# Eight DeltaNet fronts as two chains of four, and the first inversion after them

## The chip, the cores and the metric

The kernel runs on one core of a Trainium2 chip. Its time is the device time of one execution in microseconds (us). The kernel before took 3258.01 us, the median of three runs (3256.56 to 3263.23). The trace used here is of one more execution, which took 3252.63 us; its span, from the first instruction to the last, is 3250.8 us.

Engines are named as the profile names them: PE is TensorE (PEld its weight loads), DVE is VectorE, ACT is ScalarE, POOL is GpSimd, SP issues the transfers.

## The reference

A decoder trunk of two layers over 256 tokens of width 1024, one sequence. Each layer has three causal mixers on one input projection (RWKV-7, gated DeltaNet, a sparse attention), a cross-attention over 256 memory tokens, and a feed-forward part (dense in layer 0, eight experts in layer 1). The change touches the gated DeltaNet alone, eight heads of 128:

```python
q = l2norm(q.reshape(B, T, H, Dh)) * Dh ** -0.5
k = l2norm(k.reshape(B, T, H, Dh))
g = jnp.cumsum(to_chunks(g[..., None])[..., 0], axis=-1)
decay = jnp.exp(jnp.where(incl, g[..., :, None] - g[..., None, :], -jnp.inf))
kb = k * beta
Lmat = jnp.where(strict, jnp.einsum('bhnid,bhnjd->bhnij', kb, k) * decay, 0.0)
...
sol = lax.linalg.triangular_solve(Lmat + jnp.eye(C, dtype=jnp.float32), rhs,
                                  left_side=True, lower=True, unit_diagonal=True)
A_intra = jnp.where(incl, jnp.einsum('bhnid,bhnjd->bhnij', q, k) * decay, 0.0)
def step(S, inp): ...      # v_new, o_c and the next state of each chunk
```

The kernel uses chunks of 128 tokens (two per head), and in the place of the triangular solve it builds the inverse of the unit triangular matrix of each chunk, by doubling: seven levels, from blocks of 1 to blocks of 64.

## The kernel before

Each engine runs a program of its own, written out by hand; semaphores order the engines among themselves, and nothing reorders instructions on PE, DVE or ACT but the Python generators that wrote them. The DeltaNet stage stands in `gdn(l)`, once for each of three engines (PE, ACT and DVE), and runs once in each layer. It has three kinds of work.

A **front** (`front_gd`) prepares one head. PE broadcasts the head's gate row over the partitions (L879, L880) and sums the squares of q and k (L882). DVE takes the squares (L2171, L2173), adds the epsilon and makes the decay differences (L2176, L2181, L2183). ACT forms the inverse norms and the decay (L1599 to L1610). DVE scales q and k (L2187 to L2195). PE multiplies k by k and q (L887) and transposes k and v (L570). DVE multiplies by the decay and masks (L2201 to L2206). ACT moves the transposed tiles out of PSUM (L1615, L1617). A front writes temporaries in a buffer set: there are two, each with its SBUF areas and its PSUM banks.

An **inversion** (`invert` on PE, `inverted` on ACT and DVE) takes two sets of two heads, four matrices each. A level is eight matmuls with the triangular matrices (L654) and eight transposes (L570), a mask on DVE for each set (L1973), the copy of the transposes by ACT (L1405), eight matmuls (L670), and an addition on DVE for each set (L1983).

The **recurrence** (`recur_gd`) of four heads is a chain of small steps over two chunks (L928 to L951 on PE).

The order is set by the helper `beside(main, side)`: the main generator is written out up to its next `yield`, then the side generator up to its next, and so on. A front yields three times, an inversion twice in a level. Before the change:

- heads 0 and 2 run as one chain in the first buffer set, beside heads 1 and 3 as another chain in the second set: two **rounds** of two fronts;
- the first inversion (heads 0 to 3) runs in PSUM banks 2 to 5, with the fronts of heads 4 to 7 beside it, one after the other in the first buffer set;
- the second inversion (heads 4 to 7) runs with the first recurrence beside it, then the second recurrence alone.

The second buffer set lies on memory and banks of the inversion, so its fronts can't run while an inversion does:

```python
gX, gYm = [gX1, view(arena, ab_at, 4, P)], [gYm1, view(arena, ab_at + 512, 4, P)]
gt_b = view(arena, inv_at, 10, T)
kq_b, dec_b = view(arena, ab_at, TT, 2, P), view(arena, ab_at + 512, TT, P)
GD_BUFS = [(gt, kq, dec, (0, 1, 1, 6)), (gt_b, kq_b, dec_b, (2, 3, 4, 5))]
```

Of the kernel before, what the change touches and what calls it, by code (L numbers as in the profile page):

```python
# [143 lines left out]
def build(nc, x, mem, consts, params, w_in, w2, a2, v1, v2, w_uq, w_uk, w_uv, w_qI, w_mix, xa_q, xa_kv, xa_o,  # L144
          ff_g, ff_u, ff_d, router, me_g, me_u, me_d, final_norm, v_first, out):
    ctx = ExitStack()
    with ctx:
# [25 lines left out]
        def view(buf, start, *shape):  # L173
            v = buf[:, start:start + math.prod(shape)]
            names = "abcd"[:len(shape)]
            if len(shape) > 1:
                v = v.rearrange(f"p ({' '.join(names)}) -> p {' '.join(names)}", **dict(zip(names, shape)))
            return v

        def area(*shape):  # L180
            nonlocal at
            v = view(arena, at, *shape)
            at += math.prod(shape)
            assert at <= MIXF
            return v
# [42 lines left out]
        gNT, gXT, gAT = area(8, TT, P), area(8, TT, P), area(8, TT, P)  # L228
# [6 lines left out]
        gX, gYm = [gX1, view(arena, ab_at, 4, P)], [gYm1, view(arena, ab_at + 512, 4, P)]  # L235
# [5 lines left out]
        GD_BUFS = [(gt, kq, dec, (0, 1, 1, 6)), (gt_b, kq_b, dec_b, (2, 3, 4, 5))]  # L241

        def heads2(a, i):

            return a[:, 2 * i:2 * i + 2].rearrange("p a b c -> p (a b) c")
# [49 lines left out]
        def C(name, a=0, b=None):  # L295
            lo, w = CCOL[name]
            return cs[:, lo + a:lo + (w if b is None else b)]
# [17 lines left out]
        def beside(main, side, per=1, turns=None):  # L315


            n = 0
            for _ in main or ():
                for _ in range(per):  # L320
                    if side is not None and (turns is None or n < turns):
                        next(side, None)
                        n += 1
            if side is not None and turns is None:
                for _ in side:
                    pass
# [235 lines left out]
        def _(pe):  # L562
# [311 lines left out]
            def front_gd(heads, bufs):  # L874

                gt, kq, dec, (b_bc, b_ss, b_kk, b_tr) = bufs
                for h in heads:
                    sel = C("ident")[0:8, h:h + 1].to_broadcast([8, P])
                    mm(bk(b_bc, 0, T), sel, g8[0:8, :], start=True, stop=True)  # L879
                    mm(bk(b_bc, T, T), sel, b8[0:8, :], start=True, stop=True).then_inc(S["gd_bc"], 1)  # L880
                    pe.wait_ge(S["gd_sq"], c.need("gd_sq"))
                    mm(bk(b_ss), C("ones"), gt[:, 0:2, :], start=True, stop=True).then_inc(S["gd_ss"], 1)  # L882
                    yield
                    yield
                    pe.wait_ge(S["gd_fm"], c.need("gd_fm"))
                    for t in range(TT):
                        m = mm(bk(b_kk, 256 * t, 256), gt[:, 3, t * P:(t + 1) * P], kq[:, t], start=True, stop=True)  # L887
                        if t:
                            m.then_inc(S["gd_kk"], 1)
                    tr(bk(b_tr, 0, P), gt[:, 3, 0:P])  # L890
                    for t in range(TT):
                        m = tr(bk(b_tr, (1 + t) * P, P), qkv[:, 16 + h, t * P:(t + 1) * P])
                        if t:
                            m.then_inc(S["gd_tr"], 1)
                    yield

                    pe.wait_ge(S["gd_N"], c.need("gd_N"))
                    pe.wait_ge(S["gd_tm"], c.need("gd_tm"))

            def gdn(l):  # L900
                pe.wait_ge(S["gd_g"], c.need("gd_g"))
                pe.wait_ge(S["gd_ab"], c.need("gd_ab"))
                for t in range(TT):
                    release(tr(bk(4, 16 * t, 8), g8[0:8, t * P:(t + 1) * P]))
                    m = tr(bk(4, 16 * t + 8, 8), b8[0:8, t * P:(t + 1) * P])
                    if t:
                        m.then_inc(S["gd_gT"], 1)
                pe.wait_ge(S["rkv_ready"], c.need("rkv_ready"))
                second = front_gd(range(4, 8), GD_BUFS[0])
                beside(front_gd((0, 2), GD_BUFS[0]), front_gd((1, 3), GD_BUFS[1]))  # L910
                beside(invert(7, [(heads2(gNT, i), heads2(gXT, i), gX[i], gYm[i]) for i in range(2)]), second, 1)
                beside(invert(7, [(heads2(gNT, 2 + i), heads2(gXT, 2 + i), gX[i], gYm[i]) for i in range(2)]), recur_gd(0))
                beside(recur_gd(1), None)
                gate = gates_beside(side_slot, 4)
                for i in range(4):
                    pe.wait_ge(S["gt_sq"], c.need("gt_sq"))
                    mm(bk(2), C("ones"), gt[:, 0:2, :], start=True, stop=True).then_inc(S["gt_ss"], 1)

                    for _ in range(4):
                        next(gate)  # L920
                pe.wait_ge(S["gn_y"], c.need("gn_y"))
# [436 lines left out]
        def _(act):  # L1358
# [40 lines left out]
            def inverted(levels, sets):  # L1399

                for b in range(levels + 1):
                    for i, xtv in enumerate(sets if b else ()):
                        act.wait_ge(S["inv_T"], c.need("inv_T"))
                        act.wait_ge(*c.last())
                        sc.activation(xtv, bk4(4 + i), ACT.Copy).then_inc(*c.inc("inv_XT"))  # L1405
                    if b < levels:
                        if b or levels == LEVELS:
                            yield 0
                        yield 1
# [219 lines left out]

            def gdn(l):  # L1630
                sc.preload_act_table_set("natural_log_exp_and_others")
                second = front_gd(range(4, 8), GD_BUFS[0])
                beside(front_gd((0, 2), GD_BUFS[0]), front_gd((1, 3), GD_BUFS[1]))
                beside(inverted(7, [heads2(gXT, i) for i in range(2)]), second, 1)
                beside(inverted(7, [heads2(gXT, 2 + i) for i in range(2)]), recur_gd(0))
                beside(recur_gd(1), None)
                gate = side_gates(gate_gd, 2)
                for i in range(4):
                    act.wait_ge(S["gt_ms"], c.need("gt_ms"))
                    act.wait_ge(*c.last())  # L1640
                    sc.activation(gt[:, 4:6, :], gt[:, 2:4, :], ACT.Ln).then_inc(*c.inc("act_step"))
                    act.wait_ge(*c.last())
                    sc.activation(gt[:, 6:8, :], gt[:, 4:6, :], ACT.Exp, scale=-0.5).then_inc(*c.inc("gt_sd"))
                    for _ in range(4):
                        next(gate)
                gates(gate_gd)
# [258 lines left out]
        def _(dve):  # L1905
# [304 lines left out]
            def gdn(l):  # L2210
                dve.wait_ge(S["rkv_ready"], c.need("rkv_ready", 2))
                dve.wait_ge(S["gd_gT"], c.need("gd_gT"))
                v.tensor_copy(gbt, bk(4, 0, 32).rearrange("p (a b) -> p a b", a=2)).then_inc(*c.inc("dve_step"))
                dve.wait_ge(*c.last())
                t2 = lambda ap: ap.rearrange("p (a b) -> p a b", a=2)
                second = front_gd(range(4, 8), GD_BUFS[0])
                beside(front_gd((0, 2), GD_BUFS[0]), front_gd((1, 3), GD_BUFS[1]))
                beside(inverted(7, [(gX[i], gYm[i]) for i in range(2)]), second, 1)
                beside(inverted(7, [(gX[i], gYm[i]) for i in range(2)]), recur_gd(0))
                beside(recur_gd(1), None)  # L2220
                dve.wait_ge(S["gr_Of"], c.need("gr_Of", 4))
                for i in range(4):
                    o = branch[:, 2 * i:2 * i + 2, :]
                    v.tensor_tensor(gt[:, 0:2, :], o, o, ALU.mult).then_inc(*c.inc("gt_sq"))
                    dve.wait_ge(*c.last())
                    dve.wait_ge(S["gt_ss"], c.need("gt_ss"))
                    v.tensor_scalar(gt[:, 2:4, :], t2(bk(2)), 1.0 / P, EPS, ALU.mult, ALU.add).then_inc(*c.inc("gt_ms"))
                    dve.wait_ge(*c.last())
                    dve.wait_ge(S["gt_sd"], c.need("gt_sd"))
                    v.scalar_tensor_tensor(o, o, pc(l, "gdn_norm"), gt[:, 6:8, :], ALU.mult, ALU.mult).then_inc(*c.inc("gn_y" if i == 3 else "dve_step"))  # L2230
                    dve.wait_ge(*c.last())
                gated(gate_gd, False, False)
# [397 lines left out]
```

## Time and profile before

| | us |
|---|---|
| median of three runs | 3258.01 (3256.56 to 3263.23) |
| profiled execution | 3252.63 |
| its span | 3250.8 |
| layer 0, first round, second round of two fronts | 18.57, 17.24 |
| layer 0, first inversion with four fronts | 56.25 |
| layer 1, first round, second round of two fronts | 17.68, 18.53 |
| layer 1, first inversion with four fronts | 56.35 |

A round is counted from the start of its first L2171 on DVE to the start of the next round's; the last one to the end of its last L2206. The first inversion is counted from there to the start of the second inversion's transposes on PE. PEclk is the share of TensorE's full speed (2.4 GHz) that was granted; 0.5 is the lower of its two levels (1.2 GHz). Idle time in square brackets is that of the engine just before the instruction, with what it waited for behind the arrow.

### The profile page before, as it was taken

To read this page: it belongs to the slowest core of one execution; us is meant where nothing else is said; L and a number is where in the kernel's file an instruction comes from. 1 tells how busy PE (TensorE), PEld (TensorE's weight loads), DVE (VectorE), ACT (ScalarE), POOL (GpSimd) and SP (SyncE) were. 2 spreads that over 40 slices of the span, in tenths; PEclk is the share of its full clock that TensorE was granted. 3 is DMA by queue.
4 is the path that set the end of the run, shared out by engine and by line. 5 is a ranking of instruction groups with operands and counts; after the bars stand their busy time and mean duration, and the time that the engine had idled before them with its cause. 6 is when DMAs were issued, how large, how long until landed. Compare 5 with 4: busy or idle time off the path is not lost.

```text
span 3250.8 us, 62339 instructions
## 1 busy us (share of the span) xinstructions
PE 2753.5 (85%) x27223; PEld 2345.3 (72%) x27242; DVE 1932.0 (59%) x2377; ACT 1422.7 (44%) x1840; POOL 296.7 (9%) x116
## 2 busy tenths in 40 slices
PE   6889896889887989789886889887888888888887
PEld 5768783777754768577774778565878778788776
DVE  2346675732313552456666623215989899899896
ACT  2222323322313331322223222324878788788785
POOL 0000000000000000000000000000332332323322
PEclk9999997999999999999997999998999999999999
DMA  5310111023334543310110024225999999999995
GB/s 186 123 39 27 41 43 36 1 59 114 100 117 154 197 149 114 92 51 15 40 52 14 1 85 130 84 91 209 382 350 360 355 366 363 355 366 359 359 366 194
DMA packets 304015, 531.25 MB, mean 163 GB/s; under 512 B 18528, under 2 KB 145760, under 8 KB 303360
## 3 DMA queue, kind: packets, MB, share of 16 engines
q1 hardware_dynamic: 303600, 526.22, 46.9%
q8 instruction: 215, 3.52, 0.4%
q10 hardware_dynamic: 144, 1.05, 0.1%
q14 instruction: 56, 0.46, 0.0%
HBM read 525.14 MB, written 2.10 MB: 162 GB/s over the span
## 4 chain that ended last, share of the span: by engine, by line
PE 61%; DVE 20%; ACT 11%; issue 7%; DMA 0%; DVEq 0%; ACTq 0%; SPq 0%
PE bank L609 11%; PE bank L689 8%; DVE arena L2481 7%; PE bank L1231 5%; PE bank L1248 4%; PE bank L1131 4%; PE bank L570 4%; PE bank L1090 4%; ACT arena L1772 4%; PE bank L654 3%; PE bank L670 3%; PE bank L627 2%; PE bank L1275 2%; PE bank L1147 2%; DVE yacc L2489 2%
## 5 line engine op out<-in xcount | busy, mean ns | idle before, releaser
L2481 DVE TENSOR_TENSOR arena<-ring,arena 128x2048 bf16<-128x2048 f32 x336 | 813.9, 2441 | 88.7 <-ACT arena L1772 88.7
L1772 ACT ACTIVATE arena<-ring 128x2048 bf16<-128x2048 f32 x336 | 630.6, 1907 | 0.0
L1353 POOL TENSOR_TENSOR arena<-yacc,arena 128x512 bf16<-128x512 f32 x112 | 296.5, 2647 | 2921.8 <-ACT arena L1795 2921.8
L1231 PE MATMUL bank<-arena 128*128 128x0 bf16 x10752 | 491.3, 209 | 42.9 <-DVE arena L2481 32.7
L1231 PEld LDWEIGHTS bank<-arena 128*128 128x128 bf16 x10752 | 481.2, 100 | 48.7 <-DVE arena L2481 35.6
L689 PE MATMUL bank<-feat,ring 128*128 128x256 f32 x1536 | 388.5, 396 | 54.8 <-ACT ring L1389 46.3
L689 PEld LDWEIGHTS bank<-feat,ring 128*128 128x128 f32 x1536 | 291.2, 198 | 127.3 <-issue 57.8
L570 PE MATMUL bank<-cs,arena 128*128 128x128 f32 (+1 forms) x968 | 160.3, 298 | 133.1 <-DVE arena L1926 51.8
L609 PE MATMUL bank<-feat,ring 128*128 128x256 f32 x1216 | 265.4, 381 | 5.6 <-issue 5.6
L1248 PEld LDWEIGHTS bank<-arena 128*128 128x128 bf16 x5376 | 257.3, 102 | 16.2 <-issue 11.1
L1248 PE MATMUL bank<-arena 128*128 128x0 bf16 x5376 | 262.4, 213 | 1.1 <-DVE arena L2481 1.1
L609 PEld LDWEIGHTS bank<-feat,ring 128*128 128x128 f32 x1216 | 231.9, 191 | 38.8 <-issue 7.1
L570 PEld LDWEIGHTS bank<-cs,arena 128*128 128x128 f32 (+1 forms) x968 | 121.6, 153 | 154.8 <-issue 61.9
L1405 ACT ACTIVATE arena<-bank 128x512 f32<-128x512 f32 x152 | 90.8, 597 | 199.8 <-PE bank L570 196.9
L1973 DVE TENSOR_TENSOR arena<-bank,cs 128x512 f32<-128x512 f32 x152 | 105.1, 691 | 99.7 <-PE bank L654 68.8
L670 PE MATMUL bank<-arena 128*128 128x128 f32 x1024 | 129.9, 281 | 15.6 <-DVE arena L1973 11.6
L670 PEld LDWEIGHTS bank<-arena 128*128 128x128 f32 x1024 | 124.9, 195 | 22.2 <-issue 16.3
L1396 ACT ACTIVATE arena<-bank 128x256 f32<-128x256 f32 x132 | 50.3, 381 | 203.9 <-PE bank L609 137.4
L1131 PE MATMUL bank<-arena 128*128 128x256 bf16 x1056 | 118.8, 275 | 10.2 <-DVE arena L2378 10.2
L1131 PEld LDWEIGHTS bank<-arena 128*128 128x128 bf16 x1056 | 104.1, 99 | 25.5 <-issue 10.6
L1795 ACT ACTIVATE arena<-yacc 128x512 bf16<-128x512 f32 x112 | 70.6, 631 | 107.2 <-DVE yacc L2489 107.2
L1787 ACT ACTIVATE yacc<-bank 128x512 f32<-128x512 f32 x112 | 66.6, 595 | 81.8 <-PE bank L1231 81.8
(338 smaller groups left out, 3566.8 us busy)
## 6 DMA issues: line engine op xcount, KB each, us to landing
ring<-in_moe_w_gate SPq DMA_DIRECT2D x112, 1024.0 KB, 6.9
ring<-in_moe_w_up SPq DMA_DIRECT2D x112, 1024.0 KB, 6.5
ring<-in_moe_w_down SPq DMA_DIRECT2D x112, 1024.0 KB, 6.9
ring<-in_w_in SPq DMA_DIRECT2D x76, 1024.0 KB, 5.2
ring<-in_xa_w_kv SPq DMA_DIRECT2D x16, 1024.0 KB, 5.3
ring<-in_ffn_w_gate SPq DMA_DIRECT2D x11, 1024.0 KB, 5.4
ring<-in_ffn_w_up SPq DMA_DIRECT2D x11, 1024.0 KB, 5.4
ring<-in_ffn_w_down SPq DMA_DIRECT2D x11, 1024.0 KB, 6.3
```

Source lines behind the costliest of these rows:

```text
L570: return tr_(o, i_, C("ident")[0:i_.shape[0], 0:i_.shape[0]])
L609: m = mm(o, w[:, k, j * P:(j + 1) * P], src[:, k, :], start=k == 0, stop=k == kt - 1)
L670: m = mm(bk(2 + i, k * P, P), xtv[:, k, :], yv[:, k, :], start=True, stop=True)
L689: m = mm(o, w[:, k, j * P:(j + 1) * P], feat[:, k, :], start=k == 0, stop=k == KT - 1)
L1090: m = mm(bk(4 + 2 * h + t), src[:, 4 * half + k, t * P:(t + 1) * P], w[:, k, :], start=half == 0 and k == 0, stop=half == 1 and k == 3)
L1131: m = mm(bk(b, col, T), w[wi][:, k, j * P:(j + 1) * P], feat_parts[xi][:, k, :], start=n == 0 and k == 0, stop=n == 2 and k == KT - 1)
L1231: m = mm(o, w[k // 4][wi][:, k % 4, col:col + P], xg[:, e % 2, xi, k, :].shape_from_register(width[e % 2]), start=i == 0 and k == 0, stop= ...
L1248: m = mm(o, w[wi][:, j, d * P:(d + 1) * P], act_parts[xi][:, 2 * (pair % 4) + j, :].shape_from_register(width[e % 2]), start=f == 0 and h ...
L1353: nc.gpsimd.tensor_tensor(act_parts[1][:, pair, :], sil[:, q % 4], act_parts[0][:, pair, :], ALU.subtract).then_inc(S["mo_al"], 1)
L1772: sc.activation(w_parts[b][0], ring[:, b * FFN_SLOT:(b + 1) * FFN_SLOT], ACT.Copy).then_inc(S["w_hi"], 1)
L1973: v.tensor_tensor(yv, bk4(2 + i), b4(C("level", P * b, P * b + P)), ALU.mult).then_inc(*c.inc("inv_Ym" if b else "dve_step"))
L2481: v.tensor_tensor(w_parts[b][1], ring[:, b * FFN_SLOT:(b + 1) * FFN_SLOT], w_parts[b][0], ALU.subtract).then_inc(S["w_lo"], 1)
```

## The change

In each of the three engines' programs the same lines change. All eight fronts are written as two chains of four, the even heads in the first buffer set and the odd heads in the second. The first inversion follows with nothing beside it. The fronts, the inversion and the recurrence themselves, their buffers and their semaphores stay as they are, and so does everything after.

```diff
-                second = front_gd(range(4, 8), GD_BUFS[0])
-                beside(front_gd((0, 2), GD_BUFS[0]), front_gd((1, 3), GD_BUFS[1]))
-                beside(invert(7, [(heads2(gNT, i), heads2(gXT, i), gX[i], gYm[i]) for i in range(2)]), second, 1)
+                beside(front_gd((0, 2, 4, 6), GD_BUFS[0]), front_gd((1, 3, 5, 7), GD_BUFS[1]))
+                beside(invert(7, [(heads2(gNT, i), heads2(gXT, i), gX[i], gYm[i]) for i in range(2)]), None)
                 beside(invert(7, [(heads2(gNT, 2 + i), heads2(gXT, 2 + i), gX[i], gYm[i]) for i in range(2)]), recur_gd(0))
                 beside(recur_gd(1), None)
```

The changed file is shorter, so its lines on DVE's part stand up to three lower: L2171 becomes L2169, L1973 becomes L1971, L1983 becomes L1981.

On PE, what follows the last product of the second round (L887) before the change. L570 x8 are the first transposes of the inversion, L879 to L882 the front of head 4, L654 the inversion's first level of products:

```order
L887 MATMUL bank<-arena 128x256 x2
L570 MATMUL bank<-cs,arena 128x128
L570 MATMUL bank<-cs,ring 128x128 x2
L570 MATMUL bank<-cs,arena 128x128 x8
L879 MATMUL bank<-arena,cs 128x256
L880 MATMUL bank<-arena,cs 128x256
L882 MATMUL bank<-arena,cs 128x512
L654 MATMUL bank<-arena 128x128 x4
L570 MATMUL bank<-cs,arena 128x128 x4
```

The same place on PE after the change; the two groups L879 to L882 are heads 4 and 5:

```order
L887 MATMUL bank<-arena 128x256 x2
L570 MATMUL bank<-cs,arena 128x128
L570 MATMUL bank<-cs,ring 128x128 x2
L879 MATMUL bank<-arena,cs 128x256
L880 MATMUL bank<-arena,cs 128x256
L882 MATMUL bank<-arena,cs 128x512
L879 MATMUL bank<-arena,cs 128x256
L880 MATMUL bank<-arena,cs 128x256
L882 MATMUL bank<-arena,cs 128x512
L887 MATMUL bank<-arena 128x256 x2
```

The transposes L570 x8 and the inversion behind them now come after two more such rounds.

On DVE, the first level of the inversion before the change: between L1976 of level 0 and L1983 of level 1 stands the front of head 4 (L2171 to L2206):

```order
L1976 TENSOR_TENSOR arena<-cs,arena 128x512
L2171 TENSOR_TENSOR arena<-ring 128x256
L2173 TENSOR_TENSOR arena<-ring 128x256
L2176 TENSOR_SCALAR arena<-bank 128x512
L2181 TENSOR_SCALAR arena<-bank,arena 128x128 x2
L2183 TENSOR_SCALAR small<-arena,bank 128x1
L2187 TENSOR_TENSOR arena<-ring,arena 128x256
L2189 SCALAR_TENSOR_TENSOR arena<-ring,arena 128x2x128
L2191 TENSOR_TENSOR arena<-arena,bank 128x2x128
L2193 TENSOR_TENSOR arena<-arena 128x256
L2195 TENSOR_TENSOR arena<-arena 128x256
L1973 TENSOR_TENSOR arena<-bank,cs 128x512 x2
```

The same place on DVE after the change, from the last mask of level 0:

```order
L1971 TENSOR_TENSOR arena<-bank,cs 128x512
L1974 TENSOR_TENSOR arena<-cs,arena 128x512
L1971 TENSOR_TENSOR arena<-bank,cs 128x512 x2
L1981 TENSOR_TENSOR arena<-bank,arena 128x512 x2
```

The inversion's own instructions now follow each other; the front's eleven lines stand ahead of the inversion, each beside the same line of another head.

## Rows read from the trace of the kernel before

**Rows 1.** The page: span, busy time by engine, the chain that ended last.

```profile
span 3250.8 us, 62339 instructions
PE 2753.5 (85%) x27223; PEld 2345.3 (72%) x27242; DVE 1932.0 (59%) x2377; ACT 1422.7 (44%) x1840; POOL 296.7 (9%) x116
...
PE 61%; DVE 20%; ACT 11%; issue 7%; DMA 0%; DVEq 0%; ACTq 0%; SPq 0%
```

**Rows 2.** Windows: stretch, its length, busy us (x instructions) by engine, granted clock, DMA.

```profile
core 0: us, PE busy (x) PEld busy (x) DVE busy (x) ACT busy (x) POOL busy (x), PEclk, DMA share, GB/s
526.94:545.51 18.57, 12.31 (x26) 6.72 (x26) 12.25 (x28) 5.65 (x13) 0.00 (x0) 0.52 0.06 20
545.51:562.75 17.24, 9.78 (x23) 5.16 (x22) 12.25 (x28) 6.03 (x14) 0.00 (x0) 0.60 0.00 0
562.75:619.00 56.25, 46.50 (x308) 38.97 (x309) 43.85 (x84) 20.43 (x42) 0.00 (x0) 0.94 0.00 1
...
644.00:662.27 18.27, 18.27 (x159) 17.91 (x157) 10.74 (x16) 4.78 (x8) 0.00 (x0) 1.00 0.01 2
1724.20:1741.88 17.68, 11.40 (x26) 6.11 (x26) 12.26 (x29) 5.97 (x14) 0.00 (x0) 0.57 0.06 20
1741.88:1760.41 18.53, 11.20 (x22) 5.88 (x22) 12.24 (x28) 5.71 (x14) 0.00 (x0) 0.54 0.00 0
1760.41:1816.76 56.35, 46.73 (x308) 39.17 (x308) 43.85 (x84) 20.43 (x42) 0.00 (x0) 0.94 0.00 1
```

**Rows 3.** Timeline of DVE, second round of layer 0: start, us, instruction, idle before.

```profile
545.51 0.42 DVE L2171 TENSOR_TENSOR arena<-ring 128x256 f32<-128x256 f32 x1
...
547.68 0.69 DVE L2176 TENSOR_SCALAR arena<-bank 128x512 f32<-128x512 f32 x1 [1.29 <-PE bank L882]
...
552.56 0.69 DVE L2176 TENSOR_SCALAR arena<-bank 128x512 f32<-128x512 f32 x1 [2.24 <-PE bank L882]
...
554.31 0.42 DVE L2187 TENSOR_TENSOR arena<-ring,arena 128x256 f32<-128x256 f32 x1
...
561.13 0.69 DVE L2201 TENSOR_TENSOR arena<-bank,arena 128x512 f32<-128x512 f32 x1 [0.63 <-PE bank L887]
```

**Rows 4.** Timeline of ACT, the same round.

```profile
549.07 0.63 ACT L1605 ACTIVATE arena<-arena 128x512 f32<-128x512 f32 x1
```

**Rows 5.** Timeline of PE, the same round.

```profile
546.45 1.12 PE L882 MATMUL bank<-arena,cs 128*128 128x512 f32 x2 [0.78 <-DVE arena L2173]
...
550.38 2.08 PE L882 MATMUL bank<-arena,cs 128*128 128x512 f32 x2 [1.44 <-DVE arena L2173]
556.62 2.07 PE L887 MATMUL bank<-arena 128*128 128x256 f32 x4 [4.17 <-DVE arena L2195]
```

**Rows 6.** Windows around the change of the granted clock in that round.

```profile
539.00:544.00 5.00, 4.65 (x14) 3.69 (x14) 4.10 (x10) 0.75 (x2) 0.00 (x0) 0.50 0.00 0
544.00:548.00 4.00, 3.22 (x10) 1.64 (x10) 2.57 (x6) 1.14 (x3) 0.00 (x0) 0.90 0.00 0
548.00:562.00 14.00, 8.07 (x19) 4.39 (x18) 10.37 (x25) 5.18 (x12) 0.00 (x0) 0.51 0.00 1
```

**Rows 7.** Timeline of PE: an RWKV inversion alone, its transposes and third level.

```profile
403.06 1.10 PE L570 MATMUL bank<-cs,arena 128*128 128x128 f32 x8 [0.98 <-ACT arena L1405]
...
410.90 1.16 PE L654 MATMUL bank<-yacc,arena 128*128 128x128 f32 x8 [0.24 <-DVE yacc L1983]
```

**Rows 8.** Timeline of PE: start and end of the DeltaNet's first inversion in layer 0.

```profile
563.00 1.07 PE L570 MATMUL bank<-cs,arena 128*128 128x128 f32 x8 [1.32 <-DVE arena L2206]
...
616.73 0.66 PE L570 MATMUL bank<-cs,arena 128*128 128x128 f32 x4
...
619.00 1.09 PE L570 MATMUL bank<-cs,arena 128*128 128x128 f32 x8 [0.69 <-ACT arena L1405]
```

**Rows 9.** Timeline of PE: the last level of its second inversion, alone by then.

```profile
657.60 1.16 PE L654 MATMUL bank<-arena 128*128 128x128 f32 x8
...
662.27 0.66 PE L570 MATMUL bank<-cs,arena 128*128 128x128 f32 x4
```

More of the change, by code:

```diff
@@ L1631, in gdn @@
                 sc.preload_act_table_set("natural_log_exp_and_others")
-                second = front_gd(range(4, 8), GD_BUFS[0])
-                beside(front_gd((0, 2), GD_BUFS[0]), front_gd((1, 3), GD_BUFS[1]))
-                beside(inverted(7, [heads2(gXT, i) for i in range(2)]), second, 1)
+                beside(front_gd((0, 2, 4, 6), GD_BUFS[0]), front_gd((1, 3, 5, 7), GD_BUFS[1]))
+                beside(inverted(7, [heads2(gXT, i) for i in range(2)]), None)
                 beside(inverted(7, [heads2(gXT, 2 + i) for i in range(2)]), recur_gd(0))
@@ L2215, in gdn @@
                 t2 = lambda ap: ap.rearrange("p (a b) -> p a b", a=2)
-                second = front_gd(range(4, 8), GD_BUFS[0])
-                beside(front_gd((0, 2), GD_BUFS[0]), front_gd((1, 3), GD_BUFS[1]))
-                beside(inverted(7, [(gX[i], gYm[i]) for i in range(2)]), second, 1)
+                beside(front_gd((0, 2, 4, 6), GD_BUFS[0]), front_gd((1, 3, 5, 7), GD_BUFS[1]))
+                beside(inverted(7, [(gX[i], gYm[i]) for i in range(2)]), None)
                 beside(inverted(7, [(gX[i], gYm[i]) for i in range(2)]), recur_gd(0))
```

## The prediction

> **What bounds the kernel now.** I read the page first, then the time windows over the DeltaNet stage, then the timelines of DVE and PE inside it. The page says that the chain which ended last runs over PE for 61% of the span, over DVE for 20%, and over transfers for 0% [rows 1]. So a stage in which PE and DVE hand work to each other is paid in full unless something else on those two engines fills it, and no transfer stands behind it that could swallow a shift.
>
> The windows cut the stage into its parts [rows 2]. The reader should compare two things there: the length of a part, and how much of it PE and DVE are busy. A round of two fronts takes 17.24 to 18.57 us, in which DVE is busy for 12.25 and PE for 9.78 to 12.31 at a granted clock of 0.52 to 0.60: neither engine is full, the round is a chain of hand-overs. The first inversion with its four fronts takes 56.25 us in layer 0 and 56.35 in layer 1; DVE is busy for 43.85 of them and PE for 46.50 at a clock of 0.94. There the fronts fill the inversion's pauses and the inversion the fronts'. That is the stretch which the change takes apart.
>
> The DVE timeline shows where a round's time goes [rows 3]: three waits for PE, 1.29 and 2.24 us for the sums of squares (L882) and 0.63 for the products (L887), 4.16 in all. The other 13.08 of the 17.24 us DVE works, its short gaps between instructions included. A round is therefore 13.08 us plus its three waits, and the waits follow the clock: L882 lasts 1.12 us at the high clock and 2.08 at the low one [rows 5], which is the difference between the waits of 1.29 and 2.24.
>
> **The change, part by part.** No instruction is added or dropped, no transfer and no queue of SP or POOL is touched. Per layer three terms change.
>
> *Two more rounds.* Heads 4 to 7 now run as two rounds in the order of the first two; what stands between the second and the third round on each engine is what stands between the first and the second. Four rounds are measured: 18.57, 17.24, 17.68 and 18.53 us [rows 2], mean 18.0. Two cost 36.0 us; from the shortest and the longest, 34.5 to 37.1.
>
> *The inversion alone.* The trace has no DeltaNet inversion of seven levels with nothing beside it, but all its pieces. From the end of the last front to the transposes: 563.00 - 562.75 = 0.25 us [rows 2, 8]. From the transposes to the start of level 2: an RWKV inversion of the same tile shapes took 410.90 - 403.06 = 7.84 us with a little other DVE work beside it [rows 7]. Levels 2 to 6 are five levels; the last level of the second inversion, whose recurrence had ended, took 662.27 - 657.60 = 4.67 us [rows 9], with PE busy all the time at a clock of 1.00 [rows 2], so five take 23.35. The tail, from the last transposes to the next inversion, took 619.00 - 616.73 = 2.27 us [rows 8]. Sum: 0.25 + 7.84 + 23.35 + 2.27 = 33.7 us.
>
> The clock at its start is the unsure part. It could be saved some: without the RWKV work on DVE the first piece may be shorter by about 0.8 us (my estimate from the two kinds of level). It could cost more: if a whole level ran at the low clock, PE's 4.67 us of work in it would take 9.3, so +4.7. I take 0, since in both layers the transposes before the change ran at the high clock (1.07 us for eight at 563.00 [rows 8], 1.10 in the RWKV inversion [rows 7]), and the new inversion goes on without the fronts' pauses.
>
> *The stretch that goes.* 56.25 us in layer 0 and 56.35 in layer 1, 56.3 on average.
>
> Per layer: 36.0 + 33.7 - 56.3 = +13.4 us, for two layers +26.8. The second inversion, the recurrences and all that follows start from the same state and move by that much. The profiled execution took 3252.63 us, so its like would take 3279.4; the median of the runs lies 5.4 us above it, and 3258.01 + 26.8 gives 3285.
>
> Put otherwise: heads 4 to 7 cost only 56.3 - 33.7 = 22.6 us beside the inversion, and 36.0 as rounds of their own.
>
> **A rule on the clock.** In the round of layer 0, PE had worked 4.65 of 5.00 us at a clock of 0.50 when the clock rose to 0.90; then came 14 us in which it worked 8.07, at 0.51 again, with a pause of 4.17 us inside [rows 5, 6]. The Trainium skill, page "TensorE: Matmul & The Clock Gate", section "HAM oscillation — how this bites in real kernels", says that a PE which works in bursts with long pauses falls back to its slow clock in each pause and pays the ramp again at each burst. This case's trace agrees (0.51). By that rule the added rounds run as the old ones do, at 18.0 each; without it, at the clock of the stretch that they come from (0.94), it is the second rival below.
>
> **The rivals.**
>
> *First: the rounds shrink to DVE's own work (not slower).* With four heads in each chain there is more ready work about; if DVE took it in its three waits, a round would last 13.08 us, and a layer would change by 26.2 + 33.7 - 56.3 = +3.6 us, two layers by +7, and with the first piece 0.8 shorter +5.6: 3264, within 0.2%. It decides for "not slower" as soon as a round takes under about 13 us; for "faster" a round would have to take under (56.3 - 33.7) / 2 = 11.3, less than the 12.25 that DVE is busy in it. For it speaks only that PE and DVE each have idle time in a round. Against it: at 552.56 DVE ends a wait of 2.24 us for L882 of one chain, and only later, at 554.31, starts L2187 of the other chain [rows 3], whose input ACT had ready at 549.70 [rows 4]. DVE sat idle with ready work behind the waiting instruction, because that stands later in its order, and the order inside a round does not change. The Trainium skill, page "TensorE: Matmul & The Clock Gate", section "Architectural detail: the array is 16× 32×32, not 1× 128×128", says the same: ACT and DVE take their queues strictly in order. The trace agrees (the 2.24 us).
>
> *Second: the clock stays high through four rounds.* Then both L882 waits are 1.29 and the wait for L887 goes: 13.08 + 2.58 = 15.7 us. A layer changes by 31.3 + 33.7 - 56.3 = +8.7, two by +17.4: 3275. For it speaks that the clock does rise for some 4 us in a round [rows 6]; against it, that all four rounds measured fall back (0.52 to 0.60).
>
> *Third: the inversion starts at the low clock.* It comes straight out of rounds at that clock. With one level at half speed a layer gains 4.7 us more, and with rounds of 18.57 it is 37.1 + 38.4 - 56.3 = +19.2; two layers +38: 3296.
>
> *Fourth: the change does not do what it says,* in that the third round would wait for something that the first inversion used to free. The two chains use the buffer sets and banks they had, and the inversion that shares the second set now comes later than all of them; I see nothing that could wait. It would make it slower still.
>
> **How the numbers follow.** Forecast (rounds at 17.2 to 18.6 us, the inversion near 33.7 or 0.8 below): 0.76; by the shortest and the longest rounds that is +22 to +29, and with the scatter of the runs its own range is 3278 to 3292. Clock high: 0.09. Low clock at the inversion's start: 0.10. Rounds at DVE's own work: 0.04. Fourth: 0.01. The runs of one kernel scatter from 1.5 below to 5.2 above the median. The range 3272 to 3298 takes in the second and third rivals and leaves out the first. A measurement of this kernel can tell about 0.2% (6.5 us) from no change. Slower by more: the forecast, the second to the fourth rival, 0.95 after a little is left for a mistake in the pieces; within 0.2%: 0.04; faster: 0.01, since only rounds shorter than DVE's work would do it.
>
> **What would show it.** In the profile after: four rounds in each layer, the third and fourth of 17 to 18.6 us with DVE busy 12.25 of them and a clock of 0.5 to 0.6; each with waits of DVE on L882 and L887 as in [rows 3]; then an inversion of 32 to 35 us at steady levels of 4.67 us with PE full, and a second inversion as long as before. The stage's granted clock over the fronts and the first inversion should be lower than before. The prediction is wrong if a third or fourth round takes under 15 us or over 20, if a level of the lone inversion takes over 5.5 us, or if a stage after the DeltaNet shifts by other than the +13 us of its layer.

## The result, and the profile after

The changed kernel takes 3292.79 us, the median of four runs (3288.77 to 3293.77), against 3259.49 us for four runs of before (3256.56 to 3263.23): a ratio of 1.0104, interval 1.0092 to 1.0116. It is slower by 33 us; 3285 was forecast, in a range of 3272 to 3298. The profiled execution took 3292.59 us, its span is 3290.8 us.

The page of after, its first lines. Instruction counts are the same; PE's busy time grew by 29 us, DVE's did not:

```profile
span 3290.8 us, 62339 instructions
## 1 busy us (share of the span) xinstructions
PE 2782.7 (85%) x27223; PEld 2365.4 (72%) x27242; DVE 1932.2 (59%) x2377; ACT 1424.1 (43%) x1840; POOL 296.6 (9%) x116
```

PE does the same products, but more of them at the low clock, where each lasts longer. The windows of after, cut as in [rows 2], show where: four rounds of two fronts, then the lone inversion, first in layer 0, then in layer 1 (length, busy us by engine, granted clock, DMA):

```profile
534.97:552.97 18.00, 11.39 (x26) 6.10 (x26) 12.25 (x28) 5.97 (x14) 0.00 (x0) 0.57 0.06 20
552.97:571.19 18.22, 12.30 (x25) 6.84 (x26) 12.25 (x28) 5.73 (x14) 0.00 (x0) 0.53 0.00 0
571.19:589.41 18.22, 13.12 (x29) 6.71 (x27) 12.24 (x28) 6.10 (x15) 0.00 (x0) 0.54 0.00 0
589.41:606.65 17.24, 10.05 (x22) 5.59 (x22) 12.24 (x28) 5.99 (x14) 0.00 (x0) 0.60 0.00 0
606.65:640.79 34.14, 31.77 (x256) 30.54 (x256) 19.37 (x28) 8.37 (x14) 0.00 (x0) 0.95 0.00 1
...
1788.78:1807.00 18.22, 12.31 (x26) 6.84 (x26) 12.25 (x29) 5.66 (x13) 0.00 (x0) 0.53 0.00 0
1807.00:1824.24 17.24, 9.65 (x24) 5.19 (x22) 12.25 (x28) 6.04 (x14) 0.00 (x0) 0.60 0.00 0
1824.24:1858.66 34.42, 32.04 (x257) 30.82 (x257) 19.37 (x28) 8.37 (x14) 0.00 (x0) 0.95 0.00 1
```

The third and fourth rounds take 18.22 + 17.24 = 35.5 us in either layer, and look like the first two: DVE 12.25 us busy, a clock of 0.53 to 0.60. The inversion takes 34.14 and 34.42 us. Together they replace 56.25 and 56.35.

The timeline of DVE in the third round has the three waits of [rows 3] again, now with both sums at the low clock (L2174 and L2199 are the old L2176 and L2201):

```profile
574.32 0.69 DVE L2174 TENSOR_SCALAR arena<-bank 128x512 f32<-128x512 f32 x1 [2.24 <-PE bank L882]
...
579.19 0.69 DVE L2174 TENSOR_SCALAR arena<-bank 128x512 f32<-128x512 f32 x1 [2.24 <-PE bank L882]
...
587.77 0.69 DVE L2199 TENSOR_TENSOR arena<-bank,arena 128x512 f32<-128x512 f32 x1 [0.63 <-PE bank L887]
```

2.24 + 2.24 + 0.63 + 13.1 of DVE's own work is the round of 18.22.

The timeline of PE at the start of the lone inversion answers to [rows 7 to 9]:

```profile
606.90 1.06 PE L570 MATMUL bank<-cs,arena 128*128 128x128 f32 x8 [1.47 <-DVE arena L2204]
609.11 2.08 PE L654 MATMUL bank<-arena 128*128 128x128 f32 x8 [1.14 <-DVE arena L1974]
...
611.83 1.13 PE L654 MATMUL bank<-arena 128*128 128x128 f32 x8
...
615.14 1.16 PE L654 MATMUL bank<-arena 128*128 128x128 f32 x8
...
619.81 1.16 PE L654 MATMUL bank<-arena 128*128 128x128 f32 x8
...
640.79 1.09 PE L570 MATMUL bank<-cs,arena 128*128 128x128 f32 x8 [0.69 <-ACT arena L1404]
```

Level 1 still starts at the low clock (2.08 us for eight products, 1.16 later). Level 2 starts 8.24 us after the transposes in layer 0 and 8.52 in layer 1 (1824.49 to 1833.01); from there a level takes 4.67. The RWKV inversion before the change, of which the prediction took its 7.84 us, had the same two groups of products at the high clock:

```profile
405.33 1.16 PE L654 MATMUL bank<-yacc,arena 128*128 128x128 f32 x8 [1.17 <-DVE yacc L1976]
...
406.78 1.16 PE L654 MATMUL bank<-arena 128*128 128x128 f32 x8
```

From the first group to the second it took 1.45 us, the lone inversion 2.72: the low clock cost 1.27. From the second group to level 2 it took 4.12 (406.78 to 410.90), the lone inversion 3.31 (611.83 to 615.14): 0.81 were saved.

I call the piece from the first front's first square to the second inversion's transposes the **stretch** of a layer. Before it took 92.06 us in layer 0 and 92.56 in layer 1, after it takes 105.82 and 105.51: +26.7 together. The spans differ by 40.0. The other 13.3 us lie in code that is the same in both kernels: 8.0 ahead of the first front (526.94 to 534.97), 7.2 between the two stretches (1105.20 to 1112.36), and 1.9 less behind the second. What that is was the first question for the experiments.

### The profile page after: what moved, and what is told of

Its sections match the earlier page's. It is cut to its first block, busy times and chain, and to the rows that moved or that the text cites. A ratio compares the mean times of both kernels' runs of the same rounds, so it can differ in the third digit from the quotient of the medians.

```text
span 3290.8 us, 62339 instructions
## 1 busy us (share of the span) xinstructions
PE 2782.7 (85%) x27223; PEld 2365.4 (72%) x27242; DVE 1932.2 (59%) x2377; ACT 1424.1 (43%) x1840; POOL 296.6 (9%) x116
## 4 chain that ended last, share of the span: by engine, by line
PE 62%; DVE 20%; ACT 11%; issue 7%; DMA 0%; DVEq 0%; ACTq 0%; SPq 0%
PE bank L609 11%; PE bank L689 8%; DVE arena L2478 7%; PE bank L1230 5%; PE bank L570 4%; PE bank L1247 4%; PE bank L1130 4%; ACT arena L1770 3%; PE bank L654 3%; PE bank L1089 3%; PE bank L670 3%; PE bank L627 2%; PE bank L1274 2%; PE bank L1146 2%; DVE yacc L2486 2%
## 5 line engine op out<-in xcount | busy, mean ns | idle before, releaser
L689 PE MATMUL bank<-feat,ring 128*128 128x256 f32 x1536 | 394.2, 401 | 54.8 <-ACT ring L1388 46.3
L689 PEld LDWEIGHTS bank<-feat,ring 128*128 128x128 f32 x1536 | 294.6, 200 | 128.0 <-issue 57.2
L570 PE MATMUL bank<-cs,arena 128*128 128x128 f32 (+1 forms) x968 | 161.6, 299 | 134.3 <-DVE arena L1924 52.6
L609 PE MATMUL bank<-feat,ring 128*128 128x256 f32 x1216 | 267.0, 382 | 5.6 <-issue 5.6
L609 PEld LDWEIGHTS bank<-feat,ring 128*128 128x128 f32 x1216 | 233.1, 192 | 39.2 <-issue 7.1
L570 PEld LDWEIGHTS bank<-cs,arena 128*128 128x128 f32 (+1 forms) x968 | 122.8, 155 | 156.3 <-issue 62.8
L1971 DVE TENSOR_TENSOR arena<-bank,cs 128x512 f32<-128x512 f32 x152 | 105.1, 692 | 117.6 <-PE bank L654 87.7
L670 PE MATMUL bank<-arena 128*128 128x128 f32 x1024 | 131.5, 283 | 11.8 <-DVE arena L1971 11.6
L654 PE MATMUL bank<-arena 128*128 128x128 f32 x704 | 100.3, 288 | 2.4 <-DVE arena L1974 2.3
```

The source lines that it names most:

```text
L570: return tr_(o, i_, C("ident")[0:i_.shape[0], 0:i_.shape[0]])
L609: m = mm(o, w[:, k, j * P:(j + 1) * P], src[:, k, :], start=k == 0, stop=k == kt - 1)
L654: m = mm(bk(2 + i, k * P, P), nt[:, k, :], xv[:, k, :], start=True, stop=True) if b else tr(bk(2 + i, k * P, P), nt[:, k, :])
L670: m = mm(bk(2 + i, k * P, P), xtv[:, k, :], yv[:, k, :], start=True, stop=True)
L689: m = mm(o, w[:, k, j * P:(j + 1) * P], feat[:, k, :], start=k == 0, stop=k == KT - 1)
L1971: v.tensor_tensor(yv, bk4(2 + i), b4(C("level", P * b, P * b + P)), ALU.mult).then_inc(*c.inc("inv_Ym" if b else "dve_step"))
```

## The experiments

Theory A is that of the prediction: a round of two fronts costs 18 us because DVE and PE hand work to each other at a low clock, a front beside the inversion costs only 5.5 us, and nothing outside the stretch is paid for. Theory B: the changed program is slower outside the stretch too.

**The same two programs again, and each layer alone.** e1 and e2 have no edit. e3 and e4 make the change for one layer, in each engine's program:

```diff
-                second = front_gd(range(4, 8), GD_BUFS[0])
-                beside(front_gd((0, 2), GD_BUFS[0]), front_gd((1, 3), GD_BUFS[1]))
+                both = l == 0     # e4: l == 1
+                second = None if both else front_gd(range(4, 8), GD_BUFS[0])
+                beside(front_gd((0, 2, 4, 6) if both else (0, 2), GD_BUFS[0]), front_gd((1, 3, 5, 7) if both else (1, 3), GD_BUFS[1]))
```

> The kernel before, unchanged, as a second program. The profiles of before and after differ by 40.0 us in span, but the two DeltaNet stretches (from the first front to the second inversion, both layers) only by 211.3 - 184.6 = 26.7; 13.3 us lie in code that is the same in both, 8.0 of them ahead of the first front. Theory A (the change costs its stretch alone, the rest is scatter between executions, and the profile of before was a quick one): ratio 1.000 within 0.002; the stretches 92 to 93 us each as before, and the rest of the span not 3066.2 us again but some us away from it, towards 3070 to 3080. Theory B (the changed program is slower outside the stretch too): the rest stays at 3066 within 2 us.

> The changed kernel, unchanged, as a second program. Theory A: the stretches again 105 to 106.5 us each, the rest of the span anywhere in 3068 to 3080 us, and the ratio to before 1.008 to 1.010 (+27 to +33 us). Theory B: the rest stays near 3079, the ratio at 1.010 or above.

> The change in layer 0 alone; layer 1 as before. Theory A: the stretch of layer 0 is 105 to 106.5 us, that of layer 1 92 to 93, and the time is +13.4 us (ratio 1.004). Theory B (something outside the stretch is paid for as well): +17 us or more (ratio 1.005), with the rest of the span above that of before in the same job.

> The change in layer 1 alone; layer 0 as before. Theory A: the stretch of layer 1 is 105 to 106.5 us, that of layer 0 92 to 93, time +13.4 us (ratio 1.004); with the run for layer 0 alone the two add up to the whole change. Theory B: +17 us or more. A third possibility, that the shift of layer 0 alters what comes later: the two single layers would not add up to the whole.

The four shared 23 runs of before (median 3261.80 us, 3252.77 to 3271.41). "Low clock outside" is the time at the lower level outside the two stretches, added up from the trace's record of the granted clock; "rest" is the span less the stretches. These three columns are of one execution each.

| | median us (runs) | ratio, interval | stretches, layer 0 and 1 | rest | low clock outside |
|---|---|---|---|---|---|
| before, first profile | 3259.49 (4) | | 92.06, 92.56 | 3066.2 | 317.7 |
| after, first profile | 3292.79 (4) | 1.0104, 1.0092 to 1.0116 | 105.82, 105.51 | 3079.5 | 346.8 |
| e1 before again | 3260.00 (12) | 1.0000, 0.9982 to 1.0018 | 93.25, 92.55 | 3070.6 | 319.4 |
| e2 after again | 3290.58 (6) | 1.0095, 1.0073 to 1.0118 | 105.83, 104.99 | 3077.9 | 340.9 |
| e3 layer 0 alone | 3281.33 (6) | 1.0067, 1.0046 to 1.0088 | 105.85, 93.12 | 3085.6 | 374.9 |
| e4 layer 1 alone | 3276.09 (12) | 1.0044, 1.0029 to 1.0059 | 92.89, 106.98 | 3085.4 | 378.5 |

The stretches repeat within 2 us and follow the edit: +12.4 to +14.4 us where the change is made, 0 to +1.2 where it isn't. The rest scatters. It is longest in e3 and e4, whose profiled executions (3286.44 and 3287.12 us) lie 5 and 11 us above the medians of their runs; e4's is the slowest of its twelve. It grows by 19 us as the time at the low clock outside grows by 61. The windows of e4 show it in code that e4 shares with before, ahead of the first front and between the stretches (compare 526.94 us at 0.95 and 1105.20 at 0.95 before):

```profile
0.00:532.94 532.94, 442.09 (x2600) 382.16 (x2600) 266.25 (x484) 139.90 (x249) 0.20 (x4) 0.93 0.23 75
...
625.83:1738.56 1112.73, 977.37 (x5556) 789.44 (x5556) 497.27 (x836) 308.78 (x526) 0.00 (x0) 0.94 0.28 92
```

One program's runs spread by 19 us (3252.77 to 3271.41), and the first profile of before, 3252.63, is one of its quickest. e1's rest of 3070.6 is as theory A expected it, and its 4 us above before all lie ahead of the first front (530.85), where e2 takes only 2.0 more; so the 8.0 us there can be scatter. The 7.2 us between the stretches came back. The windows of that piece in before, e1, after and e2, in this order:

```profile
619.00:1724.20 1105.20, 969.24 (x5545) 782.59 (x5556) 497.28 (x835) 308.81 (x526) 0.00 (x0) 0.95 0.29 93
624.10:1729.79 1105.69, 970.32 (x5556) 782.76 (x5556) 497.23 (x835) 308.57 (x526) 0.00 (x0) 0.95 0.28 93
640.79:1753.15 1112.36, 974.08 (x5545) 788.64 (x5556) 497.43 (x836) 309.15 (x526) 0.00 (x0) 0.95 0.29 92
638.69:1752.11 1113.42, 976.77 (x5556) 789.53 (x5556) 497.23 (x835) 308.79 (x526) 0.00 (x0) 0.95 0.28 92
```

A part of them can be named. From the first sum of squares at the end of the stage to the next projection before and e1 take 34.1 us in both layers, after and e2 35.5 to 35.7: the sum begins at the low clock (2.05 us here, 1.10 before).

```profile
704.75 2.05 PE L916 MATMUL bank<-arena,cs 128*128 128x512 f32 x2 [1.57 <-DVE arena L2221]
```

e3 takes 37.2 us there in the layer that is changed and 34.1 in the other, but e4 and e5 take 34.1 in both, changed layers included. Over the whole piece between the stretches e3 takes 1116.84 us. Against a cost of the change stands e4: its layer 0 is that of before, and it takes 1112.73, though in the slowest of its runs. The medians are as divided: layer 0 alone is at +19.5 us where its stretch gives +13.8, layer 1 alone at +14.3 where its stretch gives +14.4. By the figures set beforehand e3 falls on the side of theory B (+17 or more) and e4 on that of theory A. With more runs the change is +28.8 us (3290.58 - 3261.80), and 26.7 lies inside e2's interval (+24 to +38), but below the interval of the first four runs (+30 to +38). So the stretches account for 25 to 27 us of the change. Theory B holds for some 1.5 us in a layer at the end of the stage, in both profiles of the changed kernel. Whether more of the 2 to 6 us that the medians of the changed kernel and e3 lie above their stretches belongs to the change is not settled.

**Half the dose.**

```diff
-                second = front_gd(range(4, 8), GD_BUFS[0])
-                beside(front_gd((0, 2), GD_BUFS[0]), front_gd((1, 3), GD_BUFS[1]))
+                second = front_gd((6, 7), GD_BUFS[0])
+                beside(front_gd((0, 2, 4), GD_BUFS[0]), front_gd((1, 3, 5), GD_BUFS[1]))
```

> Half the change: heads 4 and 5 as a third round, heads 6 and 7 beside the first inversion as before. Theory A (a front costs 9.0 us in a round of two and 5.5 us beside the inversion, each by itself): the first inversion with two fronts takes 34.2 + 11 = 45 us, a stretch 54 + 45 = 99 us, 6.7 above before (92.5) and 6.5 below the whole change (105.7); the time +13 us. Rival: the inversion's pauses hold two fronts for nothing and only the next two cost; then its part is 36 us or less, the stretch 90, and the time is below before.

Measured: 3274.82 us, ratio 1.0041 (1.0025 to 1.0057), +12 where the stretches of 100.28 and 99.32 give +15.0. The windows of e5, third round and inversion with two fronts, in layer 0 and then in layer 1:

```profile
569.28:587.48 18.20, 12.07 (x25) 6.09 (x23) 12.25 (x28) 6.03 (x14) 0.00 (x0) 0.54 0.00 0
587.48:633.33 45.85, 39.35 (x282) 34.70 (x282) 31.60 (x56) 14.40 (x28) 0.00 (x0) 0.93 0.00 1
1774.49:1791.74 17.25, 9.67 (x24) 5.19 (x22) 12.25 (x28) 6.03 (x14) 0.00 (x0) 0.60 0.00 0
1791.74:1837.59 45.85, 39.51 (x283) 35.03 (x283) 31.60 (x56) 14.40 (x28) 0.00 (x0) 0.93 0.00 1
```

With 0, 2 and 4 fronts beside it the inversion takes 34.3, 45.85 and 56.3 us: 5.8 us for each of the first two, 5.2 for each of the next. No front is free beside the inversion, and each is cheaper than the 9 us of a round. The rival (two fronts for nothing) falls.

**Is it the clock? Dummy products in the rounds.**

```diff
                     mm(bk(b_ss), C("ones"), gt[:, 0:2, :], start=True, stop=True).then_inc(S["gd_ss"], 1)
                     yield
+                    if b_bc == 2:
+                        mm(bk(7), C("ones"), cs[:, 0:512], start=True, stop=True)
+                        mm(bk(7, 0, 256), C("ones"), cs[:, 0:256], start=True, stop=True)
                     yield
```

> The changed kernel with two more products on PE in every round, right after the second sum of squares (L882), where PE waits 4.17 us for DVE; they go to a free bank and nobody reads them. They take 3.1 us at the low clock. Theory A (a round is 13.1 us of DVE plus waits whose length the granted clock sets): with PE busier the clock rises more often, waits of 2.24 become 1.29, rounds of 18.0 come down towards 15.7, and a stretch from 105.7 to some 97 to 101 us. Rival (the clock is not what makes the waits): rounds stay at 18 us or grow by what the dummies delay, up to 3 us each.

Measured: 3294.36 us, ratio 1.0108 (1.0081 to 1.0135); stretches of 107.63 and 104.51; rounds of 17.3 to 18.5 us. The expected gain did not come: the clock rose only in part, to 0.53 to 0.70 by round, and the waits for the sums stayed at 2.24 us or more in all eight rounds but for one of 1.68. The windows of e6's second and third round, and a wait of the third:

```profile
550.35:568.57 18.22, 14.87 (x29) 8.23 (x30) 12.24 (x28) 5.71 (x14) 0.00 (x0) 0.53 0.00 0
568.57:586.20 17.63, 13.64 (x33) 6.49 (x31) 12.26 (x29) 6.38 (x15) 0.00 (x0) 0.69 0.00 0
...
576.57 0.69 DVE L2177 TENSOR_SCALAR arena<-bank 128x512 f32<-128x512 f32 x1 [2.24 <-PE bank L882]
```

In the second round PE is busy for 14.87 of 18.22 us and still gets 0.53. In the third the clock rose behind both sums (PE's next products, at 580.63, take 1.13 us instead of 2.07), so only DVE's wait for the products went: 13.1 + 2.24 + 2.24 = 17.6. What counts for a round is the clock at its hand-overs, not its mean. The dummies fitted into the pause (4.17 us without them, 1.61 with them) and cost nothing, but this run can't tell what a round at the high clock would take.

**Real work in the rounds.** e7 is the kernel before, e8 the changed kernel; both move tiles of the DeltaNet's gate projection (64 products, 29 us of PE at the end of the stage) into PE's pauses in the rounds. Its output goes to rows of SBUF that are free, its products to banks 4 and 7, for which the second buffer set gives up one bank (PE's part of the edit is shown):

```diff
-        gate_gd = gNT.rearrange("p a b c -> p (a b c)").rearrange("p (a b) -> p a b", a=KT)
+        gate_gd = rkv[:, KT:2 * KT, :]
-        GD_BUFS = [(gt, kq, dec, (0, 1, 1, 6)), (gt_b, kq_b, dec_b, (2, 3, 4, 5))]
+        GD_BUFS = [(gt, kq, dec, (0, 1, 1, 6)), (gt_b, kq_b, dec_b, (2, 3, 3, 5))]
...
                     mm(bk(b_bc, T, T), sel, b8[0:8, :], start=True, stop=True).then_inc(S["gd_bc"], 1)
+                    fill(gate or iter(()), 1)
                     pe.wait_ge(S["gd_sq"], c.need("gd_sq"))
                     mm(bk(b_ss), C("ones"), gt[:, 0:2, :], start=True, stop=True).then_inc(S["gd_ss"], 1)
+                    fill(gate or iter(()), 2)
                     yield
...
                             m.then_inc(S["gd_tr"], 1)
+                    fill(gate or iter(()), 1)
                     yield
```

A unit of `fill` is half a tile; only the second chain has a `gate`. The tiles that are left stay at the end, one beside each normalization instead of two.

> The kernel before, with half of the DeltaNet's gate projection (4 of 8 tiles, 3.6 us of PE each) moved from the end of the stage into the two rounds, two tiles a round, in PE's pauses; the other four stay at the end, one beside each normalization instead of two. Its results go to rows of SBUF that are free by then. Theory A (PE's idle time in a round is free for other work): rounds of 16 to 18 us at a higher clock, stretches of 89 to 93 us, and the end of the stage, 34.1 us before and bound by the gate products, falls to 20 to 22; in all 13 to 17 us less per layer, 26 to 34 in all (ratio 0.990 to 0.992). Rival (the products hold up the rounds' hand-overs as long as they last): rounds grow by 5 to 7 us each, and the gain is 0 to 5 us per layer.

> The changed kernel with the whole gate projection moved into the four rounds, two tiles a round. Theory A: rounds of 16 to 18 us instead of 17.2 to 18.2, stretches of 98 to 106 us, the end of the stage 17 to 21 us instead of 34.1; in all 14 to 22 us less per layer than the changed kernel, which makes it about as fast as before (ratio 0.997 to 1.003), and slower than the two rounds with half of the gates. Rival: the rounds grow by 5 to 7 us each, and it stays above the kernel before by 1% or more.

e8: 3262.67 us, ratio 0.9998 (0.9980 to 1.0015): level with before, where the changed kernel was 29 us above it. Its stretches are 100.98 and 102.64. The windows of its four rounds in layer 0:

```profile
532.20:551.59 19.39, 16.89 (x55) 11.56 (x56) 12.25 (x29) 6.07 (x15) 0.00 (x0) 0.77 0.06 19
551.59:568.88 17.29, 15.74 (x59) 11.23 (x60) 12.25 (x29) 6.80 (x17) 0.00 (x0) 0.90 0.20 61
568.88:584.61 15.73, 14.18 (x59) 9.94 (x60) 12.25 (x29) 6.79 (x17) 0.00 (x0) 1.00 0.21 68
584.61:600.31 15.70, 14.09 (x58) 9.78 (x58) 12.25 (x28) 6.76 (x17) 0.00 (x0) 1.00 0.20 36
```

The third and fourth are rounds at the high clock: 15.7 us, with two gate tiles in each for nothing. L893 (the old L882) lasts 1.1 us in them, and DVE's waits are those that the prediction gave this case, 1.29 and 1.29. From the third round:

```profile
569.81 1.13 PE L893 MATMUL bank<-arena,cs 128*128 128x512 f32 x2
...
571.05 0.69 DVE L2197 TENSOR_SCALAR arena<-bank 128x512 f32<-128x512 f32 x1 [1.29 <-PE bank L893]
574.98 0.69 DVE L2197 TENSOR_SCALAR arena<-bank 128x512 f32<-128x512 f32 x1 [1.29 <-PE bank L893]
```

The clock is not all that sets a round. In the first and second round DVE waits 3.65 and 2.85 us for a second sum that stands behind half a gate tile on PE, and in layer 1 the four rounds take 19.05, 16.56, 16.88 and 17.28 us, the third of them at a clock of 1.00. That gate tiles brought the clock up where the dummies of e6 did not is measured; what about them does it these runs don't show.

The end of e8's stage, where no gate tile is left, takes 21.7 us in either layer (17 to 21 were expected), against 34.1 before and 35.5 and 35.7 in the changed kernel. PE's part of it in layer 0 (L930 is the old L917):

```profile
699.17 1.10 PE L930 MATMUL bank<-arena,cs 128*128 128x512 f32 x2 [1.58 <-DVE arena L2244]
704.04 2.08 PE L930 MATMUL bank<-arena,cs 128*128 128x512 f32 x2 [3.77 <-DVE arena L2244]
...
720.83 1.65 PE L619 MATMUL bank<-feat,ring 128*128 128x256 f32 x3 [3.04 <-DVE arena L2250]
```

The second to fourth sum run at the low clock (2.08 us) and wait 3.77 us for DVE each.

e7: 3247.39 us, ratio 0.9955 (0.9941 to 0.9969): faster than both kernels, but less than expected (0.990 to 0.992). Its stretches are 93.30 and 93.08 and its rounds in layer 0 take 19.41 and 17.21 us, no shorter than before: half a gate tile holds up the second sum here too. The end of the stage falls as expected. Before, PE alone bounded it; two tiles stood behind each sum of squares (L917), 34.1 us in all:

```profile
682.81 1.10 PE L917 MATMUL bank<-arena,cs 128*128 128x512 f32 x2 [1.57 <-DVE arena L2224]
683.75 3.62 PE L689 MATMUL bank<-feat,ring 128*128 128x256 f32 x16
687.84 3.72 PE L689 MATMUL bank<-feat,ring 128*128 128x256 f32 x16 [0.47 <-ACT arena L1389]
...
716.91 17.43 PE L609 MATMUL bank<-feat,ring 128*128 128x256 f32 x80
```

In e7 it takes 19.1 us, in either layer (L931 and L699 are the old L917 and L689, L619 the old L609):

```profile
691.23 1.10 PE L931 MATMUL bank<-arena,cs 128*128 128x512 f32 x2 [1.58 <-DVE arena L2247]
692.16 3.62 PE L699 MATMUL bank<-feat,ring 128*128 128x256 f32 x16
696.10 1.12 PE L931 MATMUL bank<-arena,cs 128*128 128x512 f32 x2 [0.32 <-DVE arena L2247]
...
710.30 4.91 PE L619 MATMUL bank<-feat,ring 128*128 128x256 f32 x22
```

That is 15 us less in each layer, 30 in all, and more than the 12.4 by which e8's end is shorter than 34.1 with all the gates gone: with a tile of work before each sum L931 stays at 1.1 us and waits 0.32, where e8's L930 takes 2.08 and waits 3.77. The stretches cost 1 to 2 in all; the median fell by 15.5 only. In e7's profile the low clock outside the stretches adds up to 392 us, more than in any run of the table. So the rest of the gain probably went back through the clock in code that wasn't touched; that is not shown, and why the clock is lower there is open.

**Moving the half tile behind the second sum.** In e7's two rounds of layer 0 DVE waited 3.68 and 2.85 us for the second sum of squares, which stands behind half a gate tile on PE (L2199 is the old L2176):

```profile
543.95 0.69 DVE L2199 TENSOR_SCALAR arena<-bank 128x512 f32<-128x512 f32 x1 [3.68 <-PE bank L893]
...
561.24 0.69 DVE L2199 TENSOR_SCALAR arena<-bank 128x512 f32<-128x512 f32 x1 [2.85 <-PE bank L893]
```

```diff
-                    fill(gate or iter(()), 1)
                     pe.wait_ge(S["gd_sq"], c.need("gd_sq"))
                     mm(bk(b_ss), C("ones"), gt[:, 0:2, :], start=True, stop=True).then_inc(S["gd_ss"], 1)
-                    fill(gate or iter(()), 2)
+                    fill(gate or iter(()), 3)
```

> The kernel before with half of the gate projection in its rounds, as in the run e7, but the half tile that stood ahead of the second sum of squares (L882) now stands behind it, so that three half tiles follow L882 and one follows the transposes. In e7 DVE waited 3.68 and 2.85 us for that L882, where 1.29 was the wait at the high clock. Theory A (products in a pause cost nothing, products ahead of a hand-over cost their length): the wait falls to 1.3 to 2.3 us, the two rounds of a layer from 19.4 and 17.2 to about 17.5 and 15.8, a stretch from 93.2 to some 90 us, the time 3 to 8 us below e7's 3247 (ratio to before 0.993 to 0.995). Rival (the third half tile delays L887 by as much): rounds as in e7.

Measured: 3246.16 us, ratio 0.9946 (0.9926 to 0.9966), the same as e7 within what can be told; stretches of 93.36 and 92.94. The second round's waits on DVE in e9 (L892 is the old L882, L898 the old L887):

```profile
554.22 0.69 DVE L2198 TENSOR_SCALAR arena<-bank 128x512 f32<-128x512 f32 x1 [1.29 <-PE bank L892]
558.14 0.69 DVE L2198 TENSOR_SCALAR arena<-bank 128x512 f32<-128x512 f32 x1 [1.29 <-PE bank L892]
565.85 0.69 DVE L2223 TENSOR_TENSOR arena<-bank,arena 128x512 f32<-128x512 f32 x1 [1.42 <-PE bank L898]
```

The wait for the second sum fell to 1.29 as expected (to 2.24 in the first round), and a wait of 1.42 for the products (L898) took its place (1.74 in the first round). The stretch stayed at 93 where 90 was expected: my expectation failed and the rival held. A third half tile behind the sum holds up the products instead.

## Why the prediction was right

- *Two more rounds.* Forecast 36.0 us from the mean of four rounds, measured 35.5 in either layer. They run like the first two, and the mechanism is the one given: DVE's 13.1 us plus three waits that the clock sets. e8 measured the other case at the price it was given, 15.7, in two of its eight rounds.
- *The inversion alone.* Forecast 33.7, measured 34.1 and 34.4. The steady level was exact (4.67). The start was mis-sized by 0.4 in layer 0 and 0.7 in layer 1, and that it was no more is partly luck: the low clock at its start, the third rival's mechanism, did come and cost 1.27 us in layer 0 (4.7 were its price), and the saving that the prediction had named and also put at 0 gave 0.81 of it back.
- *The clock in a round.* The prediction lays the fall of the clock to pauses like that of 4.17 us. Its own rows don't show that: L882 at 550.38 already runs at the low clock (2.08 us), and the pause begins only behind it. In e6 that pause is down to 1.61 us, and the round still gets 0.53. That the added rounds would fall back like the old ones was right; why they do is open.
- *The stretch that goes.* 56.25 and 56.35 were measured rows; e5 shows that the prices behind them add up front by front.
- *The sum.* Forecast +26.8 us, the stretches give +26.7 in the first pair of profiles and 25.0 between e1 and e2. The time moved by 33 in the first runs and 29 in the second. 3292.79 lies inside the wide range, but just above the forecast's own (3278 to 3292), and nearer to the third rival's 3296 than to 3285 (the later +29 would give 3287): not the time but the pieces tell the two apart. The sum had no term for code outside the stretch, and the end of the stage took 1.4 to 1.6 us more in either layer. One of the prediction's signs of being wrong, a stage after the DeltaNet that shifts by other than its layer's +13 us, did show: the code between the stretches took 7.2 us longer. The scatter of the runs, put at -1.5 to +5.2 us from three of them, was 9 below to 10 above the median in 23, so the forecast's own range was too narrow.
- *The rivals.* Rounds at DVE's own pace did not come: DVE still waits in order, as the timeline of the third round shows. The high clock did not come by itself. Nothing new was waited for.

## What to carry to other kernels

Two chains that each wait for the other engine were cheaper here interleaved with something that has work of another kind to give: four fronts cost 22 us beside the inversion and 35.5 as two rounds of their own. Price an edit of that kind by the stretch as a whole, with the pieces read from where they already run alone. Compare two kernels by the stretch that the edit touches before comparing their times, since the rest of the program scattered by 19 us here; then look at the rest piece by piece in a second pair of profiles, because a difference there that comes back may belong to the edit. Where TensorE idles in short pauses, real work from a later, TensorE-bound part can be done there for little: it shortened the later part by 12 to 15 us a layer. Work that stands ahead of a hand-over holds up the other engine (e7, e9). And some of it is worth leaving where it was: with half of the gates moved the end of the stage shrank to 19.1 us, with all of them to 21.7.

## What the runs showed of the hardware that was not expected

- The granted clock stayed at 0.53 in a round in which PE was busy for 14.87 of 18.22 us (e6), and was 1.00 in rounds in which it was busy for 14.2 of 15.7 (e8). The dummies of e6 were two products in one place of a round, the gate tiles of e8 sixteen in three places; which difference matters was not tested.
- A round at a mean clock of 0.69 (e6) took 17.63 us, only 0.6 less than one at 0.54 in the changed kernel (18.22), because the clock was low at both sums and high only behind them.
- Runs of one program on one core spread by 19 us (3252.77 to 3271.41, 23 runs of before); 29 and 13 more runs of before spread by 24 and 25. In the first six profiles the time outside the stretches grew from 3066 to 3086 us as the time at the low clock there grew from 318 to 378, but not all of it goes with the clock: e1 took 4 us longer than before ahead of the first front, with 2 us more at the low clock there. The spread differs between programs: e7's 12 runs lie within 3 us.
